# Attention scores in three rounded passes with the mask added on VectorE, and reordered loads around the per-layer embedding

**Trace summary.** One profiled execution on the slowest core, in us unless ns is written; L12 is line 12 of the kernel. 1 busy time (PEld: TensorE's weight loads), 2 busy tenths in 40 slices (PEclk: granted clock), 3 DMA queues, 4 the chain that ended last, 5 costly groups with the idle time before them and its releaser, 6 DMA issues.

```text
span 2665.4 us, 33976 instructions
## 1 busy us (share of the span) xinstructions
PE 2459.3 (92%) x11760; PEld 1975.2 (74%) x11760; DVE 1711.4 (64%) x1793; ACT 1325.1 (50%) x1435; POOL 340.3 (13%) x348
## 2 busy tenths in 40 slices
PE   6998999989849999999979999998939999999998
PEld 5777777777637888888768777776827888888876
DVE  5435345453568888888746455455276888888864
ACT  4223122231236777777654343343136777777762
POOL 1000000000111222221111000000021222222111
PEclk8999999999869999999989999998969999999999
DMA  6314223133379999999951422321079999999961
GB/s 215 119 52 139 81 94 126 51 122 116 112 275 358 373 373 376 374 373 373 364 166 41 115 76 62 99 75 48 1 267 356 374 375 373 373 373 373 376 223 48
DMA packets 310328, 576.92 MB, mean 216 GB/s; under 512 B 24320, under 2 KB 67328, under 8 KB 310144
## 3 DMA queue, kind: packets, MB, share of 16 engines
q1 hardware_dynamic: 293648, 527.92, 55.6%
q0 software_dynamic: 16624, 48.25, 6.9%
HBM read 547.80 MB, written 30.43 MB: 217 GB/s over the span
## 4 chain that ended last, share of the span: by engine, by line
PE 79%; DVE 7%; DMA 5%; issue 4%; ACT 3%; SPq 2%; POOL 0%; DVEq 0%; ACTq 0%; POOLq 0%
PE bank L1229 34%; PE bank L1334 32%; PE bank L1193 4%; DMA wt<-in_exp_w_down 4%; PE bank L1201 4%; PE bank L1491 2%; PE bank L1509 2%; DVE w_parts L1740 1%; DVE d_parts L544 1%; SPq L659 1%; ACT w_parts L979 1%; ACT d_parts L535 1%; SPq L697 1%; PE bank L1490 0%; DVE top_i L1713 0%
## 5 line engine op out<-in xcount | busy, mean ns | idle before, releaser
L1740 DVE TENSOR_TENSOR w_parts<-wt,w_parts 128x2048 fp32r<-128x2048 f32 x384 | 862.2, 2285 | 174.8 <-ACT w_parts L979 173.7
L979 ACT CAST w_parts<-wt 128x2048 fp32r<-128x2048 f32 x384 | 729.3, 1914 | 179.0 <-PE bank L1334 108.3
L1334 PE MATMUL bank<-w_parts,m_xt 128*128 128x512 f32 x3168 | 745.8, 395 | 22.3 <-DVE m_xt L1732 20.5
L1334 PEld LDWEIGHTS bank<-w_parts,m_xt 128*128 128x128 f32 x3168 | 601.3, 191 | 148.6 <-issue 12.9
L1229 PE MATMUL bank<-d_parts,xt 128*128 128x512 f32 (+1 forms) x2016 | 419.6, 365 | 10.1 <-DVE n_qk L1843 3.2
L1229 PEld LDWEIGHTS bank<-d_parts,xt 128*128 128x128 f32 x2016 | 342.4, 190 | 76.1 <-issue 15.6
L544 DVE TENSOR_TENSOR d_parts<-raw,d_parts 128x512 fp32r<-128x512 f32 (+1 forms) x176 | 221.2, 1271 | 256.7 <-ACT d_parts L535 256.2
L535 ACT CAST d_parts<-raw 128x512 fp32r<-128x512 f32 (+1 forms) x176 | 187.7, 1081 | 343.0 <-PE bank L1229 343.0
L1334 PE MATMUL bank<-w_parts,m_hidt 128*128 128x512 f32 x1440 | 335.6, 391 | 2.0 <-DVE w_parts L1740 2.0
L1334 PEld LDWEIGHTS bank<-w_parts,m_hidt 128*128 128x128 f32 x1440 | 267.8, 188 | 57.8 <-DVE w_parts L1740 2.1
L1229 PE MATMUL bank<-xt,d_parts 128*128 128x512 f32 (+1 forms) x1536 | 287.2, 343 | 18.1 <-DVE d_parts L544 15.5
(11 more groups left out here) (169 smaller groups left out, 2007.3 us busy)
## 6 DMA issues: line engine op xcount, KB each, us to landing
wt<-in_exp_w_gate SPq DMA_DIRECT2D x128, 1024.0 KB, 14.1
wt<-in_exp_w_up SPq DMA_DIRECT2D x128, 1024.0 KB, 14.8
wt<-in_exp_w_down SPq DMA_DIRECT2D x128, 1024.0 KB, 15.4
raw<-in_ret_w_in SPq DMA_DIRECT2D x32, 1024.0 KB, 5.2
raw<-in_na_w_in SPq DMA_DIRECT2D x24, 1024.0 KB, 5.2
raw<-in_ret_w_in SPq DMA_DIRECT2D x32, 512.0 KB, 4.4
raw<-in_ret_w_out SPq DMA_DIRECT2D x16, 1024.0 KB, 4.9
raw<-in_ple_w_gate SPq DMA_DIRECT2D x8, 1024.0 KB, 9.1
```

The source lines that it names most:

```text
L979: nc.scalar.copy(w_parts[c % RING][:, 0, :], wt[:, c // 2, c % 2 * 2048:c % 2 * 2048 + 2048])\
L1334: last = nc.tensor.matmul(b[:, :], lhs[x][:, 4 * half + j, :], w[:, k, j, :], start=(c % 2 == 0 and j == 0 and x == k == 0), stop=(half == ...
L1740: v.tensor_tensor(w_parts[k % RING][:, 1, :], wt[:, k // 2, k % 2 * 2048:k % 2 * 2048 + 2048], w_parts[k % RING][:, 0, :].bitcast(F32), AL ...
```

**Timings so far.**

| what | before |
|---|---|
| median of three runs | 2668.18 us |
| the profiled execution | 2667.06 us, span 2665.4 us |
| TensorE matmuls busy | 2459.3 us (92%) |
| VectorE busy | 1711.4 us (64%) |
| ScalarE busy | 1325.1 us (50%) |
| share of TensorE in the chain that ended last | 79% |
| dense products held up by VectorE's drain of q and k (L1843) | 3.2 us |
| attention, whole | about 1478 to 1862 us of the span |
| granted clock of TensorE | 0.96 of full speed, mean |

**Task.**

```python
def neighbourhood_attention(h, w_in, rpb, w_out):      # 16 heads of 64
    qkv = (h @ w_in).reshape(B, rows, 64, 3, 16, 64)...
    q, k, v = qkv[0] * 64 ** -0.5, qkv[1], qkv[2]
    def row_block(r):
        ...
        bias = rpb_of_row_and_column + mask_add         # mask_add: 0 or -1e30
        s = jnp.einsum('bhnid,bhanjd->bhniaj', q_r, k_rows) + bias
        p = softmax(s)
        return jnp.einsum('bhniaj,bhanjd->bhnid', p, v_rows)
    ...
    return out @ w_out

def per_layer_embedding(h, p_i, norm_g, w_up, w_gate):
    gate = jax.nn.sigmoid(rms_norm(h, norm_g) @ w_gate)
    return (p_i @ w_up) * gate

for i in range(2):
    h = h + mixer_i(rms_norm(h, mix_norm[i]))
    h = h + expert_choice_moe(rms_norm(h, ffn_norm[i]), ...)
    h = h + per_layer_embedding(h, p[i], ...)
return rms_norm(h, final_norm)
```

**Change tried.** Queries and keys are kept as a high and a low fp32r tile, made by ScalarE and VectorE. The score is three passes over them, with no mask product. VectorE adds mask and bias in SBUF one unit ahead (`masked`), and one instruction then adds the scores, scales by -1 and takes the minimum; the exponential scales by -1. The dense products of attention use two banks, and the bank that the output transposes had is given up for the banks of "o". The p rows are loaded by GpSimd's queue after the last loop of scatters. Gate chunks 3 and 4 are loaded ahead of the residual, and ScalarE rounds chunk 1 ahead of the last expert's second output. The gain of the fifth norm is loaded after attention.

```diff
-    place = {"s": [0, 1], "pt": [2, 3], "o": [4, 5], "tr": [6]}
+    place = {"s": [0, 1], "pt": [2, 3], "o": [4, 5], "tr": [4, 5]}
...
-        banks = place.get(k[0], [7])
+        banks = place.get(kind, [6, 7])
...
-        n_qk = put("n_qk", [P, 4, TOK], 48)
+        n_qk = [put(f"n_qk{k}", [P, 4, TOK], kb, F32R) for k, kb in enumerate((48, 188))]
...
-                split_done(sp, l, "last", 7)
-                rows = natural_rows if l else column_rows
-                for dram, tiles in rows(p_prompt[l, 0], p_sample[l, 0], e_p):
-                    sp.dma_start(tiles, dram).then_inc(p_in[l], 16)
...
+                for c in range(3, 5):
+                    raw_free(sp, f"ple{l}", c - 2)
+                    chunk(f"ple{l}", c, srcs[c])
                 sp.wait_ge(moe_added[l], 16 * EXPERTS)
                 for t in range(TT):
                     for dram, tile in tile_rows(rows_summed[l], t, order):
                         sp.dma_start(tile, dram).then_inc(resid_in[t], 16)
-                for c in range(3, 5):
-                    raw_free(sp, f"ple{l}", c - 2)
-                    chunk(f"ple{l}", c, srcs[c])
...
                 scatter("moe", EXPERTS - 3, EXPERTS - 3)
+                split_done(pool, l, "last", 7)
+                rows = natural_rows if l else column_rows
+                for dram, tiles in rows(p_prompt[l, 0], p_sample[l, 0], e_p):
+                    pool.dma_start(tiles, dram).then_inc(p_in[l], 16)
                 scatter("last", 0, EXPERTS - 2)
...
+                split_done(act, l, "down", 11)
+                high_of_chunk(act, f"ple{l}", 1, dst=e_w[1][:, 0, :])
                 output("down", 1, 0, EXPERTS - 1)
...
-                        nc.tensor.matmul(b[:, 0:nk * P], ident16[:, :], mask[:, m0:m0 + nk * P], start=True, stop=False)
-                        nc.tensor.matmul(b[:, 0:nk * P], n_qk[a:a + NA_DH, h // 2, t * P:(t + 1) * P],
-                                         n_qk[a:a + NA_DH, 2 + h // 2, k0 * P:(k0 + nk) * P],
-                                         start=False, stop=True).then_inc(full, 1)
+                        for qk, kk in ((0, 0), (1, 0), (0, 1)):
+                            last = nc.tensor.matmul(b[:, 0:nk * P], n_qk[qk][a:a + NA_DH, h // 2, t * P:(t + 1) * P],
+                                                    n_qk[kk][a:a + NA_DH, 2 + h // 2, k0 * P:(k0 + nk) * P],
+                                                    start=(qk == kk == 0), stop=(kk == 1))
+                        last.then_inc(full, 1)
...
-                if kind[-1] == "k" and k >= 2:
+                if kind[-1] == "k":
                     b, done = filled(dve, phase, key, i)
-                    v.tensor_copy(n_qk[:, k, a:a + w], b[:, 0:w]).then_inc(done, 1)
+                    dve.wait_ge(na_high, high_count(phase, key, i))
+                    high, low = (x[:, k, a:a + w] for x in n_qk)
+                    if k < 2:
+                        v.scalar_tensor_tensor(out=low, in0=b[:, 0:w], scalar=NA_DH ** -0.5, in1=high.bitcast(F32),
+                                               op0=ALU.mult, op1=ALU.subtract).then_inc(done, 1)
+                    else:
+                        v.tensor_tensor(low, b[:, 0:w], high.bitcast(F32), ALU.subtract).then_inc(done, 1)
...
+            def masked(u, q):
...
+                v.tensor_tensor(by_row(n_b[:, u % 2, 0:nk * P]), by_row(mask[:, m0:m0 + nk * P]), bb[:, rel:rel + nk],
+                                ALU.add).then_inc(na_mask, 1)
...
-                        v.tensor_tensor(scored, scores, bb[:, rel:rel + nk], ALU.add).then_inc(done, 1)
-                        drained(dve, phase, ("s", u), i)
-                        chain.link(v.tensor_reduce(mx[:, u % 2:u % 2 + 1], n_s[:, u % 2, 0:nk * P], AX_X, ALU.max))
-                        v.tensor_scalar(nmx[:, u % 2:u % 2 + 1], mx[:, u % 2:u % 2 + 1], -1.0, None, ALU.mult)\
-                            .then_inc(na_max, 1)
+                        dve.wait_ge(na_mask, at(u + 1, len(units), q))
+                        hold(dve)
+                        v.tensor_tensor_reduce(out=n_s[:, u % 2, 0:w], in0=b[:, 0:w], in1=n_b[:, u % 2, 0:w], scale=-1.0,
+                                               scalar=-3 * MASKED, op0=ALU.add, op1=ALU.min,
+                                               accum_out=nmx[:, u % 2:u % 2 + 1]).then_inc(done, 1)
+                        if u + 1 < len(units):
+                            masked(u + 1, q)
```

More of the change, by code:

```diff
@@ L209, in na_keys @@
     for k in keys:
-        n = seen.get(k[0], 0)
-        seen[k[0]] = n + 1
-        banks = place.get(k[0], [7])
+        kind = k[0] if k[0] in place else "dense"
+        n = seen.get(kind, 0)
+        seen[kind] = n + 1
+        banks = place.get(kind, [6, 7])
         out.append((k, banks[n % len(banks)]))
@@ L293, in build @@
         n_s = put("n_s", [P, 2, 3 * P], 90)
+        n_b = put("n_b", [P, 2, 3 * P], 93)
         n_p = put("n_p", [P, 2, 3 * P], 168)
@@ L361, in build @@
         plan_ple(0)
-        psum.add("na0", [(k, 7) for k in NA_NEXT])
+        psum.add("na0", [(k, 6 + n % 2) for n, k in enumerate(NA_NEXT)])
         psum.add("tail3", [(("T3", TT - 1, c), 4 + c) for c in range(2)])
@@ L460, in build @@
         ple_gated = [sem(f"ple_gated{l}") for l in range(2)]
-        na_bias, na_max, na_exp = [sem(f"na_bias{g}") for g in range(2)], sem("na_max"), sem("na_exp")
+        na_high, na_mask = sem("na_high"), sem("na_mask")
+        na_bias, na_exp = [sem(f"na_bias{g}") for g in range(2)], sem("na_exp")
         def fill(pe, phase, key, i=0):
@@ L506, in prompt_ready, with high_count @@
             eng.wait_ge(bank_free[b], at(first, per, q))
+        def high_count(phase, key, i):
+            kind, k = key
+            first = {"na0": 0, "na": 4 if kind == "qk" else 8, "nal": 4 + 8 * (QUADS - 1)}[phase]
+            return at(first + k + 1, 8 if phase == "na" else 0, i)
         def raw_free(eng, phase, c, i=0):
@@ L859, in _ @@
             embedding(0)
-            load_gain(4)
             pool.wait_ge(bias_table, 16 * (COLS_S + COLS_P))
@@ L868, in _ @@
                     load_bias(q + 1, g)
+            matmuls_done(pool, "nal", ("s", TT * QUAD - 1))
+            load_gain(4)
             norm(4, 1, 1)
@@ L1088, in gate @@
                     nc.scalar.activation(e_sig[:, k, :], b[:, :], ACT.Sigmoid).then_inc(done, 1)
-                split_done(act, l, "down", 11)
-                high_of_chunk(act, phase, 1, dst=e_w[1][:, 0, :])
                 matmuls_done(act, f"down{l}", "y1")
@@ L1126, in product_out @@
                 a, w = (0, SEQ_P) if kind[0] == "n" else (SEQ_P, SEQ_S)
-                if kind[-1] == "k" and k < 2:
-                    b, done = filled(act, phase, key, i)
-                    nc.scalar.mul(n_qk[:, k, a:a + w], b[:, 0:w], NA_DH ** -0.5).then_inc(done, 1)
+                if kind[-1] == "k":
+                    b, _ = filled(act, phase, key, i)
+                    if k < 2:
+                        nc.scalar.mul(n_qk[0][:, k, a:a + w], b[:, 0:w], NA_DH ** -0.5).then_inc(na_high, 1)
+                    else:
+                        nc.scalar.copy(n_qk[0][:, k, a:a + w], b[:, 0:w]).then_inc(na_high, 1)
                 elif kind[-1] == "v" and k % 2 == 0:
@@ L1136, in _ @@
             high_of_chunk(act, "na0", 2)
-            matmuls_done(act, "na0", ("nqk", 3))
+            for f in range(2, 4):
+                product_out("na0", ("nqk", f), 0)
             high_of_chunk(act, "na0", 3)
@@ L1155, in attention @@
                         w = NA_KEYS[t][1] * P
-                        act.wait_ge(na_max, at(u + 1, n, q))
+                        drained(act, phase, ("s", u), i)
                         if u >= 2:
@@ L1159, in attention @@
                         nc.scalar.activation(n_p[:, u % 2, 0:w], n_s[:, u % 2, 0:w], ACT.Exp, bias=nmx[:, u % 2:u % 2 + 1],
+                                             scale=-1.0,
                                              accum_out=den[:, t % 2, h:h + 1]).then_inc(na_exp, 1)
@@ L1486, in attention @@
                         t, h = score
-                        k0, nk, m0 = NA_KEYS[t]
+                        k0, nk, _ = NA_KEYS[t]
                         b, full = fill(pe, phase, ("s", u), i)
                         a = h % 2 * NA_DH
-                        nc.tensor.matmul(b[:, 0:nk * P], ident16[:, :], mask[:, m0:m0 + nk * P], start=True, stop=False)
-                        nc.tensor.matmul(b[:, 0:nk * P], n_qk[a:a + NA_DH, h // 2, t * P:(t + 1) * P],
-                                         n_qk[a:a + NA_DH, 2 + h // 2, k0 * P:(k0 + nk) * P],
-                                         start=False, stop=True).then_inc(full, 1)
+                        for qk, kk in ((0, 0), (1, 0), (0, 1)):
[3 more added lines that the diff above has]
+                        last.then_inc(full, 1)
                     if trans:
@@ L1846, in product_out @@
```

(30 more changed lines are left out.)

**Outcome.** Faster: a run takes 1.3% less time than it did.

The changed kernel takes 2635.66 us (median of four runs, 2626.44 to 2638.1), against 2668.76 us for the kernel before (four runs): the ratio is 0.9869, 95% interval 0.9842 to 0.9896, or 33 us less. The forecast was 2622 us.

A forecast was written before the change was run, and what follows sets the result against it. The prediction took TensorE to set the time in attention and summed 39 - 5 + 3 + 8 - 1.5 + 1.5 = 45 us, from 2668 to 2623 us. It predicted 2622 us, range 2602 to 2643.

The forecast's parts named there:

- Three passes at 0.13 us each: Attention's 96 score units: three passes take 0.39 us where two products took 0.74 us, 39 us less in sum.
- VectorE's load hardly changes: Attention: VectorE loses and gains about equal work per unit and quad, and at 55% busy stays behind TensorE.
- 5 us given back in the last quad: Last quad's tail, without dense products: VectorE and ScalarE may set the pace, so 5 us of the gain is lost.
- Two dense banks, 3 us: Attention: most of 3.2 us of waits on drained banks and 2.0 us before the first quad go, 3 us gained.
- Gate chunks first, layer 0: 8 us: Between layer 0's expert mixture and gate: the 9.6 us wait shrinks, residual rows come 1 to 2 us later; gain 8 us.
- The same order in layer 1: 1.5 us lost: Layer 1: nothing waits for gate chunks as in layer 0, and the later residual rows cost 1.5 us.
- p rows on GpSimd's queue: 1 to 2 us gained: Moving the p rows off SyncE's queue moves the same bytes at a saturated rate: 1 to 2 us gained.
- The feared other side: Score units: 64-row part products at the unsplit product's pace cost 107 us more, about 2770 us; chance of slower 0.03.

**Why the prediction was right in its direction and too large in its gain.**

The kernel became faster, as forecast, and 2635.7 us lies in the stated range of 2602 to 2643 us. The forecast gain was 45 us and the measured one 33 us.

Attention became 27.1 us shorter (387.6 to 360.5 us), of the 31.7 us between the two spans. Attention runs in four quads of 24 score units, one unit a step; in most steps of the first three quads and of the first part of the last, dense products fill TensorE, and in the last quad's end none do. The gain has two causes of about the same size, and the forecast had little but the first.

The first cause is the passes. With the old two products put back on TensorE and everything else kept as changed, the kernel went from 2635.7 to 2651.2 us and attention from 360.5 to 373.6 us: three passes in place of two products are worth 13 us of attention. They gain 16.1 us in its first three quads (275.5 against 291.6 us) and lose 2.9 us in the last (85.0 against 82.1 us).

The second cause is the rest of the change, 14 us of attention: 1.5 us in the first three quads (293.1 to 291.6 us) and 12.5 us in the last (94.6 to 82.1 us), both read with the old products on TensorE. In the last quad's end TensorE's wait for VectorE's copy shrank from 1.97 to 0.3 us, and its clock stayed at 2.4 GHz where it had fallen to 1.2 GHz. VectorE's shorter work behind the scores (0.55 + 0.08 us, not 0.55 + 0.55 + 0.15 us) is the likely reason; no run tried it without the new banks.

**Three passes at 0.13 us each.** The forecast read 0.13 us from a dense product of 256 columns and made 39 us of it. This step failed. Three passes measured 0.55 us, and a step gained 0.20 us (384 columns: 3.26 to 2.96 us, 0.30 us), so 64 x 0.20 + 32 x 0.30 = 22 us. The dense product uses 128 rows and the score 64. With 128 rows in the three passes (the scores of two heads are then mixed) and nothing else changed, they took 0.35 us, the dense products behind them 0.2 us less, and the kernel 2607.3 us. With the three passes done twice each added one cost 0.12 us. So the surplus is paid at the switch between 128-row and 64-row weights, about 0.2 us in and 0.2 us out, once a unit; in steps with transposes it is 0.33 us in all (4.12 to 3.79 us). The kernel before paid it too: its step took 3.70 us, and its parts at their rates make 0.12 + 0.42 + 2.75 = 3.3 us, where 0.42 us is an estimate from its own rows (384 columns took 0.84 us and 256 took 0.63 us, so 128 columns cost 0.21 us). The 0.62 us read for its score product held the way in, and by replacing it with dense rates the forecast took away a cost that stays.

The Trainium skill, page "TensorEngine Tiling (Array Packing)", section "Tiling Modes", states that changing the tiling mode, as against the tile, drains TensorE. This case's traces agree that the switch costs time: the step falls from 3.50 to 3.10 us when all its matmuls have 128 rows. They do not show whether the 0.4 us is a drain.

**VectorE's load hardly changes, and 5 us given back in the last quad.** The load did hardly change (82.85 to 81.32 us in 150 us). A second step failed here: because the load hardly changes, the forecast put VectorE's new work at nothing. But in the last quad's end TensorE waits for VectorE, and there it counts how long VectorE takes behind one score. The rest of the change gave that quad 12.5 us, for which the forecast had no term. The 5 us given back, since VectorE and ScalarE might set the pace there, had the right mechanism and were too small. The passes were to gain about a quarter of their sum in that quad, 22 / 4 = 5.5 us at the measured rates, and lost 2.9 us, so 8.4 us were given back. What a wait costs there is mostly clock: behind one of 1.97 us TensorE ran at 1.2 GHz to the end of the quad, after the change behind one of 1.01 us. With 30 passes added to that end, TensorE never waited for the copy, the clock held, and the quad took 80.7 us instead of 85.0 us. The forecast had 39 - 5 = 34 us for the passes, of which 13 us were measured, and left out these 12.5 us. That the two errors partly cancel is luck.

**Two dense banks, 3 us.** About right, in another form. Ahead of the first quad the three products took 2.9 us less, and in attention the waits on drained dense banks (3.2 and 1.6 us) went; 3.6 us of waits for split weights came in their place. All that is not the passes is worth 1.5 us in the first three quads; no run tried the banks alone.

**Gate chunks first, layer 0: 8 us.** The mechanism was right: the 9.6 us wait is gone, and so is the half-clock stretch behind it (24 gate products in 7.97 us at a granted clock of 0.69, against 5.72 us for the 24 before the wait). A shorter one stands behind the later residual tile instead (0.76 from 1368 to 1374 us). The residual's delay was sized at 1 to 2 us and measured 4.2 us, as the tile now lands behind chunks of 1 MB. Net, the next projection started 6.8 us earlier. In the profiles of five further kernels with the same order of loads, the stretch from the mixture's last output products to attention took 1.0 to 3.1 us more than in that of the changed kernel, so this gain too is 4 to 7 us.

**The same order in layer 1: 1.5 us lost.** The term was mis-sized: 5.3 us are lost between the release of the residual and the first gate product (13.0 to 18.3 us). With the residual put first again in that layer alone, it was 14.2 us.

**p rows on GpSimd's queue: 1 to 2 us gained.** No gain is seen: the last output products of layer 0's mixture start at 1335.4 us, at 1335.1 us before, and at 1337.4 to 1340.6 us in the profiles of five further kernels with the same loads. In layer 1 the residual is released about 1.1 us later behind the mixture's last products (12.7 to 13.8 us), because the last scatter of GpSimd's queue is issued late. No run moved the p rows alone. The Trainium skill, "Trainium Kernel Development and Optimization", section "Key Constraints", says that DMAs of all issuing engines share the same 16 DMA engines, and that issuing from several saves only the sequencer's issue time; the starts agree with it, within their spread of 5 us.

The feared other side, a 64-row pass at the pace of the unsplit product (about 2770 us), did not come: a pass costs 0.12 us.

**What to carry to other kernels.**

Price a small matmul from a row of the same shape, rows and neighbours included: between 128-row and 64-row weights this kernel pays 0.33 to 0.4 us per round trip, as much as three 256-column passes, and it paid it with the unsplit fp32 product as well as with the rounded passes. Where steps of TensorE get short, ask which engine sets the pace there and price that engine's work behind one item, not its share of busy time: the same three passes gained 16.1 us where dense products filled the steps and lost 2.9 us in the quad whose end had none. Look there also for the wait behind which the clock falls, since the stretch behind it costs more than the wait (at least 8 us behind one of 1.01 us). An early weight load helps only where nothing critical is released behind it: the same reordering gained 4 to 7 us net in layer 0 and cost 5.3 us in layer 1, of which 4.1 us came back when it was undone there.

**What the runs showed of the hardware that I had not expected.**

- The switch costs on both sides. With 128 rows throughout it was gone: 0.55 to 0.35 us for the three passes, and 2.93 to 2.98 against 2.75 us for the twelve dense products behind them.
- More work was faster locally: 30 extra passes shortened the last quad from 85.0 to 80.7 us. With all score passes doubled that quad took 85.6 us, 0.6 us more than without, while the first three quads grew by 30.7 us.
- The clock fell to half after waits of 1.97 and 1.01 us in stretches where TensorE was busy 8.25 to 9.34 of 10 us; in the kernel with the old passes put back it held with 9.66 of 10 us and a wait of 0.3 us. The longer wait is not always the dearer one: with 128 rows in the score passes TensorE waited 0.90 and 1.59 us, and the clock was at half for about 3 us, where behind 1.01 us it stayed there to the end of the quad. What exactly makes it fall and rise stays open; no run here varied the wait alone.
